# Down quads of a hybrid decoder layer: weight sums on VectorE, another order of ScalarE's copies, decay parameters in pieces

## The chip, the cores and the metric

The kernel runs on one core of a Trainium2 chip. Its metric is the time on the device in microseconds (us); the median of three runs of the kernel before is 2228.3 us (2228.14 to 2229.11). Engines are called TensorE (PE), VectorE (DVE), ScalarE (ACT), GpSimd (POOL) and SyncE (SP), which here issues DMAs.

## The reference

One layer of a decoder is computed for a prompt of 1024 tokens and for 8 sequences of 8 tokens, 1088 columns in all, in fp32:

```python
x = x + 0.5 * swiglu(rmsnorm(x, g_ffn1), w1_gate, w1_up, w1_down)     # ffn1
h = rmsnorm(x, g_mix) @ w_in        # then RG-LRU and sliding-window attention, w_out
x = x + concat([lru_out, attn_out]) @ w_out
x = x + cross_attend(rmsnorm(x, g_xattn), mk, mv, w_cq, w_co)
x = x + 0.5 * swiglu(rmsnorm(x, g_ffn2), w2_gate, w2_up, w2_down)     # ffn2
y = rmsnorm(x, g_final)
# swiglu(x) = (silu(x @ w_gate) * (x @ w_up)) @ w_down, D_MODEL 1024, D_FF 2816
# inside RG-LRU: log_a = -8 * r * softplus(-lam); softplus(-lam) is the "decay parameters" here
```

## The kernel before

Each fp32 product is made of three: an operand is split into a high part (a copy to a shorter format, `hi`) and the rest (`lo = raw - hi`), and TensorE adds hi x hi, hi x lo and lo x hi (lines 913 to 915). ScalarE makes the high parts, VectorE the low ones.

The large products of the two feed-forward blocks are done in *quads*. A quad is a 2 x 2 block product with seven multiplications in place of eight (a Strassen-Winograd scheme): TensorE goes through seven *steps*, 0 to 6, each with its own weights (a piece of the raw weights or a sum of pieces, `sums`) and its own moving operand (a piece of the activations, `act`, or a sum of pieces, `t`). Each block has 32 quads. Quads 0 to 19 make gate and up products. Quads 20 to 31 are the *down quads*: they multiply by the down weights and add 0.5 of the result to `x`. They come in three groups of four: group 0 (quads 20 to 23) sums over 4 pairs of rows, group 1 (24 to 27) over 3, group 2 (28 to 31) over 2. So a step has 24, 18 or 12 matmuls of 272 columns. `KH`, `kh` in the code is this number of pairs. After quad 31 come 24 short tiles of the rest of the down product (L1037 on), whose results VectorE takes into `x` (L2314).

What is done for a quad `u`:

- *Weights of the next quad.* While TensorE works on quad `u`, ScalarE copies the high part of weight `j` of quad `u+1` as soon as step `j` of `u` is done (L1596), and VectorE makes the low part (L2135). Four weights are sums: two additions (s0, s1) before weight 1 is copied, one (s1 anew) after the low part of weight 1, one (s0 anew) after the low part of weight 3. In gate and up quads VectorE makes them (L2118 on, L2140); in down quads GpSimd does (L800 to 824).
- *Evictions.* VectorE takes six results of a quad from PSUM (`quad_ev`, U2, C11, U3, C22, C21, C12 in this order). ScalarE keeps the product of step 0 as `p1` first (L1613). TensorE's step 2 waits for `p1`, its step 4 for U2, its step 6 for C22 of its own quad.
- *Additions to x.* GpSimd adds three of the results to `x` in each down quad (L798).
- *Refills.* The down quads of a group share their seven moving operands, and each group has its own. They are loaded from DRAM over the ones in use (`load_moving`, each as soon as the last quad of the group before has done with it), then copied by ScalarE (`refill_hi`, L1639) and subtracted by VectorE (`refill_lo`, L2221). The first quad of a group (`opens_group`: 20, 24, 28) needs refill `j` for step `j`. Every engine runs its instructions in the order of the program, so the place of each refill among the weight copies and evictions is fixed in `quad`, `quad_tail` and `down_quad`.

In the first block, `lru_parameters` (L2411, 26 instructions on 128x4 elements, each waiting for the one before, with one exponential by ScalarE) stands between VectorE's last eviction and its first take of the short tiles. TensorE can be eight short tiles ahead of VectorE.

Weight 6 of the down quads lies in the memory of `rstd` (`dq_hi6`, `dq_lo6`), which quad 19 still reads; so ScalarE's copy of weight 6 for quad 20 waits until VectorE has finished quad 19 (L1594).

## Time and profile before

| | |
|---|---|
| median of three runs | 2228.3 us |
| the profiled execution | 2233.29 us, its span 2231.5 us |
| TensorE matmuls busy | 2129.9 us, 95% of the span |
| VectorE busy | 1549.9 us, 69% |
| ScalarE busy | 774.5 us, 35% |
| GpSimd busy | 754.5 us, 34% |
| mean granted TensorE clock | 0.983 of full speed |

The down quads of the first block run from about 506 to 720 us of the span, those of the second from about 1954 to 2168. "Idle before" in a row is the time that the engine stood still before this instruction, with what ended it; "issue" means that the profile shows no releaser.

### The profile page before, as it was taken

To read this page: it belongs to the slowest core of one execution; us is meant where nothing else is said; L and a number is where in the kernel's file an instruction comes from. 1 tells how busy PE (TensorE), PEld (TensorE's weight loads), DVE (VectorE), ACT (ScalarE), POOL (GpSimd) and SP (SyncE) were. 2 spreads that over 40 slices of the span, in tenths; PEclk is the share of its full clock that TensorE was granted. 3 is DMA by queue.
4 is the path that set the end of the run, shared out by engine and by line. 5 is a ranking of instruction groups with operands and counts; after the bars stand their busy time and mean duration, and the time that the engine had idled before them with its cause. 6 is when DMAs were issued, how large, how long until landed. Compare 5 with 4: busy or idle time off the path is not lost. (4 is left out here: it accounts for less than half of the span.)

```text
span 2231.5 us, 39345 instructions
## 1 busy us (share of the span) xinstructions
PE 2129.9 (95%) x15452; PEld 2017.5 (90%) x15452; DVE 1549.9 (69%) x2109; ACT 774.5 (35%) x1342; POOL 754.5 (34%) x675
## 2 busy tenths in 40 slices
PE   6899999998998999999999999998999999989998
PEld 6799999998998888877898888988999999989997
DVE  7977767767668678799626155269777777776684
ACT  6422322333324224557402034144223223333332
POOL 1111111114455146768635320521121111244562
PEclk9999999999999999999999999999999999999999
DMA  3322322345423031143411062313223223454322
GB/s 139 108 87 98 118 95 98 116 170 205 148 94 126 19 138 38 68 135 102 173 38 58 19 242 79 129 46 115 80 98 135 78 98 126 175 191 148 108 95 81
DMA packets 69336, 246.31 MB, mean 110 GB/s; under 512 B 8167, under 2 KB 20455, under 8 KB 54119
## 3 DMA queue, kind: packets, MB, share of 16 engines
q1 hardware_dynamic: 66272, 241.38, 29.9%
q10 hardware_dynamic: 2951, 3.35, 0.5%
q8 instruction: 80, 1.31, 0.2%
q14 instruction: 33, 0.27, 0.0%
HBM read 178.41 MB, written 63.51 MB: 108 GB/s over the span
## 5 line engine op out<-in xcount | busy, mean ns | idle before, releaser
L913 PE MATMUL ps<-act_hi,op_hi 128*128 128x272 f32 x1712 | 498.4, 291 | 43.5 <-issue 21.1
L914 PE MATMUL ps<-act_lo,op_hi 128*128 128x272 f32 x1712 | 498.8, 291 | 0.0
L915 PE MATMUL ps<-act_hi,op_lo 128*128 128x272 f32 x1712 | 498.1, 291 | 0.0
L913 PE MATMUL ps<-t_hi,op_hi 128*128 128x272 f32 x1392 | 402.3, 289 | 0.2 <-DVE hid_t L2080 0.2
L915 PE MATMUL ps<-t_hi,op_lo 128*128 128x272 f32 x1392 | 402.1, 289 | 0.0
L914 PE MATMUL ps<-t_lo,op_hi 128*128 128x272 f32 x1392 | 402.0, 289 | 0.0
L781 POOL TENSOR_TENSOR hid_o<-hid_o 128x544 f32<-128x544 f32 x80 | 122.2, 1527 | 799.7 <-DMA hid<-hid_o 636.8
L913 PEld LDWEIGHTS ps<-act_hi,op_hi 128*128 128x128 f32 x1712 | 327.8, 191 | 46.4 <-issue 31.3
L1596 ACT ACTIVATE op_hi<-sums 128x512 fp32r<-128x512 f32 (+2 forms) x232 | 139.0, 599 | 600.4 <-DVE sums L2144 214.5
L914 PEld LDWEIGHTS ps<-act_lo,op_hi 128*128 128x128 f32 x1712 | 327.5, 191 | 0.0
L915 PEld LDWEIGHTS ps<-act_hi,op_lo 128*128 128x128 f32 x1712 | 327.1, 191 | 0.0
L913 PE MATMUL ps<-act_hi,w_hi 128*128 128x288 f32 (+1 forms) x864 | 291.0, 337 | 7.4 <-DVE act_lo L2059 2.0
L915 PE MATMUL ps<-act_hi,w_lo 128*128 128x288 f32 (+1 forms) x864 | 284.5, 329 | 0.0
L913 PEld LDWEIGHTS ps<-t_hi,op_hi 128*128 128x128 f32 x1392 | 263.0, 189 | 0.4 <-issue 0.4
L915 PEld LDWEIGHTS ps<-t_hi,op_lo 128*128 128x128 f32 x1392 | 263.0, 189 | 0.0
L914 PEld LDWEIGHTS ps<-t_lo,op_hi 128*128 128x128 f32 x1392 | 262.4, 189 | 0.0
L914 PE MATMUL ps<-act_lo,w_hi 128*128 128x288 f32 (+1 forms) x792 | 261.0, 330 | 0.0
L754 POOL TENSOR_TENSOR w_hi<-w_raw,ones 128x256 fp32r<-128x256 f32 x148 | 133.8, 904 | 335.3 <-PE ps L915 241.0
L2135 DVE TENSOR_TENSOR op_lo<-sums,op_hi 128x512 fp32r<-128x512 f32 (+2 forms) x232 | 201.5, 869 | 22.7 <-ACT op_hi L1596 22.5
L913 PEld LDWEIGHTS ps<-act_hi,w_hi 128*128 128x128 f32 x864 | 163.6, 189 | 25.5 <-issue 7.8
L915 PEld LDWEIGHTS ps<-act_hi,w_lo 128*128 128x128 f32 x864 | 163.6, 189 | 12.7
L755 POOL TENSOR_TENSOR w_lo<-w_raw,w_hi 128x256 fp32r<-128x256 f32 x172 | 160.6, 939 | 18.0 <-ACT w_hi L1812 6.4
(348 smaller groups left out, 4069.2 us busy)
## 6 DMA issues: line engine op xcount, KB each, us to landing
raw_gu<-in_w_gu SPq DMA_DIRECT2D x40, 1024.0 KB, 5.6
w_raw<-in_w_plain SPq DMA_DIRECT2D x54, 512.0 KB, 3.3
hid_t<-hid_o SPq DMA_DIRECT2D x20, 1088.0 KB, 4.8
hid<-hid_o SPq DMA_DIRECT2D x20, 1088.0 KB, 4.0
raw_dq<-in_w_dq SPq DMA_DIRECT2D x8, 1024.0 KB, 4.8
ck_T<-in_ck SPq DMA_DIRECT2D x8, 1024.0 KB, 6.7
cv_n<-in_cv SPq DMA_DIRECT2D x8, 1024.0 KB, 5.3
act_raw<-hid SPq DMA_DIRECT2D x6, 1088.0 KB, 7.2
```

The costliest lines, as they stand in the source:

```text
L754: steps.done(pool.tensor_tensor(hi[:, r, :], raw[:, r, :], one, ALU.mult))
L755: ins = pool.tensor_tensor(lo[:, r, :], raw[:, r, :], hi[:, r, :].bitcast(F32), ALU.subtract)
L781: pool.tensor_tensor(h[to], h[a], h[b], ALU.subtract).then_inc(f["t_made"], 1)
L913: pe.matmul(out, wh, ah, start=(first and n == 0), stop=False, skip_group_check=goes_on)
L914: pe.matmul(out, wh, al, start=False, stop=False, skip_group_check=goes_on)
L915: ins = pe.matmul(out, wl, ah, start=False, stop=end, skip_group_check=goes_on)
L1596: act.activation(hi, src, ACT.Copy).then_inc(f["w_hi"], 1)
L2135: dve.tensor_tensor(lo, src, hi.bitcast(F32), ALU.subtract).then_inc(f["w_lo"], 1)
```

## The change

- The four weight sums of a down quad move from GpSimd to VectorE (`quad_sums`, `quad_lo`). The two of the next quad stand right behind the low part of weight 6; in quads 20, 24 and 28 they stand behind refill 5.
- ScalarE's refills 4, 5 and 6 stand in the first quad of the group, ahead of the weight copies of steps 0, 1 and 2, and behind `p1`. Before, 4 and 5 stood at the end of the quad before, ahead of `p1`, and 6 behind weight 0. VectorE's refill 3 of group 0 moves into quad 19, its refills 4 to 6 into the first quad.
- Quads 20 and 21 keep weight 6 in the memory that the up quads use (`late()`: the memory of `rstd` serves from quad 22 on). That memory lies in rows 2 and 3 of `x`, so SyncE brings these rows of `x` back behind quad 21.
- The decay parameters are computed in six pieces in quads 21, 22, 23, 25, 26 and 27 of the first block, the exponential at the end of quad 21.

```diff
+    def late(self):
+        return self.i is None and self.n >= QUADS + 2
...
-            hi, lo = (dq_hi, dq_lo) if u.down() else (op_hi, op_lo)
+            hi, lo = (dq_hi, dq_lo) if u.late() else (op_hi, op_lo)
...
                 for n in range(QUADS + 3, ALL_QUADS):
                     load_down(f, dq, n)
+                    if n == QUADS + 3:
+                        sp.wait_ge(f["quad_mm"], upto(f, "quad_mm", STEPS * (QUADS + 2)))
+                        x_again(1)
+                        sp.wait_ge(f["hid_out"], upto(f, "hid_out", 16 * (FI + 1)))
+                        x_again(0)
...
-                for v in range(QUADS - 1, ALL_QUADS):
...
-                        pool.tensor_tensor(s0, raw[:, 1, 0:kh, :], raw[:, 1, kh:2 * kh, :], ALU.add)\
-                            .then_inc(f["w_sum"], 1)
...
+                for v in range(QUADS, ALL_QUADS):
+                    u = Quad(v)
+                    add_part(f, u, 0, 0, 1, u2, U2)
+                    add_part(f, u, 1, 1, 0, p1, U3)
+                    add_part(f, u, 2, 1, 1, p1, C22)
...
                     if j == 0 and u.later():
                         keep_p1(f, u)
+                    if u.opens_group() and j < 3:
+                        refill_hi(f, u.group(), 4 + j)
...
-                    if u.ends_before_group() and j >= 2:
+                    if u.ends_before_group() and 2 <= j < 6:
                         refill_hi(f, u.group() + 1, j - 2)
-                    if u.ends_before_group() and j == STEPS - 1:
-                        refill_hi(f, u.group() + 1, 5)
-                    if u.opens_group() and j == 0:
-                        refill_hi(f, u.group(), 6)
+                    if n == QUADS + 1 and j == STEPS - 1 and f["n"] == 0:
+                        lru_parameters()
...
                 quad_lo(f, u, s, 6)
                 if u.opens_group():
-                    refill_lo(f, g, 5)
+                    refill_lo(f, g, 4)
+                if prepare and not u.opens_group():
+                    quad_sums(f, n, 1 - s)
                 made(1)
...
                 with_p1(u2)
+                if u.opens_group():
+                    refill_lo(f, g, 5)
+                    if prepare:
+                        quad_sums(f, n, 1 - s)
                 low(0)
+                lru_part(f, u.n)
                 if u.opens_group():
                     refill_lo(f, g, 6)
...
             ffn_layer(ffn["ffn1"], "ffn1")
-            lru_parameters()
```

VectorE, first block, quad 24, from the low part of weight 6 to eviction C11. `t_lo` and `act_lo` are refills, `u_103` is the eviction U2, `x<-ps,x` is C11, `sums` are the weight sums. Before:

```order
L2135 TENSOR_TENSOR dq_lo_105<-sums_101,dq_hi_104 128x384
L2221 TENSOR_TENSOR t_lo<-t_raw_127,t_hi 128x1632
L2259 SCALAR_TENSOR_TENSOR u_103<-ps,p_102 128x544
L2135 TENSOR_TENSOR op_lo_74<-raw_dq_109,op_hi_67 128x384
L2221 TENSOR_TENSOR act_lo<-act_raw,act_hi 128x3x544
L2255 SCALAR_TENSOR_TENSOR x<-ps,x 128x544
```

And now:

```order
L2122 TENSOR_TENSOR dq_lo_105<-sums_101,dq_hi_104 128x384
L2240 TENSOR_TENSOR act_lo<-act_raw,act_hi 128x3x544
L2278 SCALAR_TENSOR_TENSOR u_103<-ps,p_102 128x544
L2240 TENSOR_TENSOR t_lo<-t_raw_127,t_hi 128x1632
L2113 TENSOR_TENSOR sums_100<-raw_dq_109 128x384
L2115 TENSOR_TENSOR sums_101<-sums_100,raw_dq_109 128x384
L2122 TENSOR_TENSOR op_lo_74<-raw_dq_109,op_hi_67 128x384
L2240 TENSOR_TENSOR act_lo<-act_raw,act_hi 128x3x544
L2274 SCALAR_TENSOR_TENSOR x<-ps,x 128x544
```

Between U2 and C11 there were one weight and one refill; now there are one weight, two refills and two sums.

ScalarE at the same place, from weight 5 of quad 24 on; `p_102<-ps` is `p1`, `t_hi` and `act_hi` are refills, `op_hi_68<-sums_101` is weight 1 of quad 25. Before:

```order
L1596 ACTIVATE op_hi_72<-raw_dq_108 128x384
L1639 ACTIVATE t_hi<-t_raw_126 128x1632
L1596 ACTIVATE dq_hi_104<-sums_101 128x384
L1639 ACTIVATE act_hi<-act_raw 128x3x544
L1639 ACTIVATE t_hi<-t_raw_127 128x1632
L1613 ACTIVATE p_102<-ps 128x544
L1596 ACTIVATE op_hi_67<-raw_dq_109 128x384
L1639 ACTIVATE act_hi<-act_raw 128x3x544
L1596 ACTIVATE op_hi_68<-sums_101 128x384
```

And now:

```order
L1586 ACTIVATE op_hi_72<-raw_dq_108 128x384
L1609 ACTIVATE t_hi<-t_raw_126 128x1632
L1586 ACTIVATE dq_hi_104<-sums_101 128x384
L1603 ACTIVATE p_102<-ps 128x544
L1609 ACTIVATE act_hi<-act_raw 128x3x544
L1586 ACTIVATE op_hi_67<-raw_dq_109 128x384
L1609 ACTIVATE t_hi<-t_raw_127 128x1632
L1586 ACTIVATE op_hi_68<-sums_101 128x384
L1609 ACTIVATE act_hi<-act_raw 128x3x544
```

`p1` has moved ahead of two refills, and the last refill has moved behind weight 1, which needs the sums.

## Rows read from the trace of the kernel before

**Rows 1.** Order of time, TensorE, first block: start, duration, instruction, idle before it.

```profile
520.09 0.57 PE L913 MATMUL ps<-act_hi,op_hi 128*128 128x272 f32 x1 [7.84 <-issue]
...
608.17 0.36 PE L913 MATMUL ps<-act_hi,op_hi 128*128 128x272 f32 x1 [2.70 <-issue]
...
618.50 0.37 PE L913 MATMUL ps<-act_hi,dq_hi 128*128 128x272 f32 x1 [1.07 <-issue]
...
673.89 0.36 PE L913 MATMUL ps<-act_hi,op_hi 128*128 128x272 f32 x1 [2.51 <-DVE op_lo L2135]
681.97 0.37 PE L913 MATMUL ps<-act_hi,dq_hi 128*128 128x272 f32 x1 [1.83 <-issue]
...
737.64 0.80 PE L913 MATMUL ps<-act_hi,dn_hi 128*128 128x512 f32 x1 [4.44 <-DVE x L2314]
```

**Rows 2.** Windows: width, busy time (x instructions) of each engine, clock, DMA share, GB/s.

```profile
485.00:725.00 240.00, 221.72 (x1718) 219.84 (x1717) 170.73 (x203) 88.75 (x129) 116.71 (x85) 0.97 0.43 155
1960.00:2160.00 200.00, 183.41 (x1419) 181.71 (x1418) 141.27 (x172) 71.52 (x113) 102.65 (x77) 0.97 0.39 137
520.09:525.60 5.51, 5.51 (x25) 5.51 (x26) 5.51 (x5) 2.33 (x2) 4.81 (x2) 0.52 0.68 252
608.17:616.00 7.83, 7.83 (x62) 7.83 (x63) 7.83 (x8) 3.13 (x5) 6.47 (x3) 1.00 0.32 101
682.20:685.60 3.40, 3.40 (x17) 3.40 (x17) 2.68 (x4) 1.14 (x3) 2.49 (x3) 0.53 0.38 154
737.64:743.85 6.21, 6.21 (x15) 4.87 (x16) 5.53 (x15) 3.51 (x8) 0.00 (x0) 0.50 0.00 0
1968.14:1972.70 4.56, 4.56 (x20) 4.56 (x21) 4.56 (x5) 2.33 (x2) 3.85 (x2) 0.51 0.63 217
2122.60:2126.10 3.50, 3.50 (x18) 3.50 (x18) 3.50 (x5) 0.22 (x1) 3.42 (x2) 0.53 1.04 398
```

**Rows 3.** Order of time, ScalarE, start of quad 20.

```profile
515.03 0.63 ACT L1596 ACTIVATE dq_hi<-sums 128x512 fp32r<-128x512 f32 x1 [4.16 <-DVE hid_o L2177]
...
519.39 0.60 ACT L1613 ACTIVATE p<-ps 128x544 f32<-128x544 f32 x1
...
520.41 2.01 ACT L1639 ACTIVATE act_hi<-act_raw 128x2176 fp32r<-128x2176 f32 x1
```

**Rows 4.** Order of time, VectorE, quads 23 and 24.

```profile
595.00 0.72 DVE L2259 SCALAR_TENSOR_TENSOR p<-ps,p 128x544 f32<-128x544 f32 x1 [0.66 <-PE ps L915]
595.64 0.71 DVE L2255 SCALAR_TENSOR_TENSOR x<-ps,x 128x544 f32<-128x544 f32 x1
...
612.36 2.67 DVE L2221 TENSOR_TENSOR act_lo<-act_raw,act_hi 128x1632 fp32r<-128x1632 f32 x1
```

**Rows 5.** Groups by form, VectorE, 485 to 725 us: count, busy us, mean ns, idle.

```profile
L2221 DVE TENSOR_TENSOR t_lo<-t_raw,t_hi 128x2176 fp32r<-128x2176 f32 x3 | 7.3, 2420 | 0.0
L2221 DVE TENSOR_TENSOR t_lo<-t_raw,t_hi 128x1632 fp32r<-128x1632 f32 x3 | 5.5, 1848 | 0.0
L2221 DVE TENSOR_TENSOR t_lo<-t_raw,t_hi 128x1088 fp32r<-128x1088 f32 x3 | 3.8, 1280 | 0.0
...
L2135 DVE TENSOR_TENSOR dq_lo<-sums,dq_hi 128x512 fp32r<-128x512 f32 x4 | 2.7, 684 | 0.0
L2135 DVE TENSOR_TENSOR dq_lo<-sums,dq_hi 128x384 fp32r<-128x384 f32 x4 | 2.2, 544 | 0.0
L2135 DVE TENSOR_TENSOR dq_lo<-sums,dq_hi 128x256 fp32r<-128x256 f32 x4 | 1.6, 412 | 0.0
```

**Rows 6.** Order of time, GpSimd, quad 23.

```profile
595.87 1.36 POOL L798 TENSOR_TENSOR x<-x,p 128x544 f32<-128x544 f32 x1 [4.59 <-DVE p L2259]
```

**Rows 7.** Order of time, ScalarE, quad 24.

```profile
613.39 0.53 ACT L1596 ACTIVATE op_hi<-sums 128x384 fp32r<-128x384 f32 x1 [3.45 <-POOL sums L814]
```

**Rows 8.** Order of time, VectorE, first instruction of the decay parameters.

```profile
723.90 0.16 DVE L2415 TENSOR_SCALAR lrup<-cst 128x4 f32<-128x4 f32 x1
```

**Rows 9.** DMA issues: count, KB each, median us to landing.

```profile
x<-in_x SPq DMA_DIRECT2D x4, 1088.0 KB, 6.3
```

More of the change, by code:

```diff
@@ L246, in half, with parts_of @@
             return row[:, h * TH:(h + 1) * TH].rearrange("p (a n) -> p a n", a=2)
+        def parts_of(u, s):
+            kh = u.pairs()
+            return kh, (raw_dq[kh][s] if u.down() else raw_gu[s]), sums[0][:, 0:kh, :], sums[1][:, 0:kh, :]
         def weight_parts(u, s, j):
-            kh = u.pairs()
-            raw = raw_dq[kh][s] if u.down() else raw_gu[s]
-            hi, lo = (dq_hi, dq_lo) if u.down() else (op_hi, op_lo)
-            s0, s1 = (t[:, 0:kh, :] for t in sums)
+            kh, raw, s0, s1 = parts_of(u, s)
+            hi, lo = (dq_hi, dq_lo) if u.late() else (op_hi, op_lo)
             src = (raw[:, 0, 0:kh, :], s1, raw[:, 0, kh:2 * kh, :], s0, s0, raw[:, 1, kh:2 * kh, :], s1)[j]
@@ L606, in load_ffn, with x_again @@
                 load_down(f, dq, QUADS + 2)
-                for q in DOWN_PAIRS:
-                    if q == 1:
-                        sp.wait_ge(f["quad_mm"], upto(f, "quad_mm", STEPS * QUADS))
-                    if q == 0:
-                        sp.wait_ge(f["hid_out"], upto(f, "hid_out", 16 * (FI + 1)))
+                def x_again(q):
                     i = DOWN_PAIRS.index(q)
@@ L990, in quad @@
                 kh = u.pairs()
-                hi, lo = (dq_hi, dq_lo) if u.down() else (op_hi, op_lo)
+                hi, lo = (dq_hi, dq_lo) if u.late() else (op_hi, op_lo)
                 def read(which, before):
@@ L1593, in quad_hi @@
                     act.wait_ge(f["w_sum"], u.count(4, upto(f, "w_sum", {1: 2, 4: 4, 6: 3}[j])))
-                if j == 6 and u.down() and u.n == QUADS:
+                if j == 6 and u.late() and u.n == QUADS + 2:
                     act.wait_ge(f["hid_f"], upto(f, "hid_f", 2 * NC + 4 * (FI - 1)))
@@ L1614, in keep_p1, with refill_hi @@
                    .then_inc(f["p1_kept"], 1)
+            def refill_hi(f, g, j):
+                act.wait_ge(*refilled(f, g, j))
+                hi, _, raw = operand(j, DOWN_GROUPS[g][1])
+                act.activation(hi, raw, ACT.Copy).then_inc(f["mv_hi"], 1)
             def quad(f, u, s, prepare=True, end=None):
@@ L2135, in quad_lo @@
                 dve.tensor_tensor(lo, src, hi.bitcast(F32), ALU.subtract).then_inc(f["w_lo"], 1)
-                if u.down():
-                    return
                 if j in (2, 3):
@@ L2140, in quad_lo @@
                 if j == 2:
[L2141 to L2142 removed]
+                    dve.tensor_tensor(s1, raw[:, 0, kh:2 * kh, :], s1, ALU.subtract).then_inc(f["w_sum"], 1)
                 if j == 3:
[L2144 to L2145 removed]
+                    dve.tensor_tensor(s0, raw[:, 0, 0:kh, :], raw[:, 1, 0:kh, :], ALU.subtract).then_inc(f["w_sum"], 1)
             def quad_part(f, u, s, which, between=lambda: None):
@@ L2200, in quad @@
                 quad_lo(f, u, s, 6)
-                if prepare and not n.down():
+                if prepare:
                     quad_sums(f, n, 1 - s)
@@ L2301, in down_quad @@
                 add_bank(0, 1, 2)
+                low(5)
                 refill(3)
-                low(5)
-                refill(4)
                 if final:
```

99 lines of the change are left out of this document (39 added, 60 removed).

## The prediction, made before the changed kernel ran

> **What bounds the kernel now.** I looked first at how much of the span each engine is busy (the table): TensorE is far ahead, so a change in the down quads is worth what it does to TensorE's idle time and clock there. Next I read TensorE in order of time through both stretches of down quads and kept only the instructions with idle time ahead of them [rows 1]. The reader is to see that it stands still at fixed places: 7.84 us in quad 20 (ahead of step 2), 2.70 and 1.07 in quad 24 (steps 2 and 6), 2.51 and 1.83 in quad 28 (steps 2 and 6). By the first two windows it idles 240.00 - 221.72 = 18.3 us in the first block and 200.00 - 183.41 = 16.6 in the second [rows 2]; the five waits above make 15.95 of the first, so 2.3 are left for small waits in quads 30 and 31. Third, the clock. After some of these waits TensorE runs at a granted clock near 0.5 (1.2 GHz where full is 2.4): for 5.51 us behind the 7.84, for 3.40 behind the 1.83, for 4.56 and 3.50 at the same places of the second block [rows 2]. At half speed, half of such a stretch is lost: 2.75, 1.7, 2.3, 1.75. Behind the 2.70 in quad 24 the clock stayed at 1.00 [rows 2].
>
> So the down quads cost, above TensorE's own work, 18.3 + 2.75 + 1.7 = 22.75 us in the first block and 16.6 + 2.3 + 1.75 = 20.65 in the second. A third place is the 4.44 us ahead of the ninth short tile, which ends when VectorE takes the first result [rows 1]; VectorE had been on the decay parameters since 723.90 [rows 8]. Behind it 6.21 us run at clock 0.50 [rows 2], 3.1 lost: 7.5 together. All that the change can give back is 22.75 + 20.65 + 7.5 = 50.9 us.
>
> **What goes.** The decay parameters leave that place: 7.5 us gained, in the first block alone. In the quads they are 26 instructions of some 0.2 us (0.16 [rows 8] and the wait for its result), at most six in one quad. Counted as below, a quad of group 1 leaves VectorE 15.75 - 6 x 0.64 - 11 x 0.46 - 2.8 - 0.5 = 3.5 us, and in quad 27 they stand ahead of the refills; I cost them at nothing. If that cover is gone, they cost their 5 us. ScalarE's table load and exponential lie at the end of quad 21, where it is idle most of the time.
>
> Step 2 of quad 20 waited for `p1`. ScalarE made it at 519.39, as the third instruction behind the weight copy at 515.03 that had waited 4.16 us for VectorE to be done with quad 19 [rows 3]. Both causes go: weight 6 is elsewhere, and `p1` stands ahead of refills 4 and 5. In quads 24 and 28 `p1` moves up in the same way. So the step 2 waits go (7.84 + 2.70 + 2.51). What is late next is VectorE: step 6 of the opening quad waits for eviction C22, and all refills, weights and now the sums stand in one row ahead of it.
>
> **The row ahead of C22.** I count from the moment when step 4 of the quad before is done (eviction U3 there, at 595.00 for quad 24) to C22 of the opening quad. For step 6 to start without a wait TensorE leaves this time: its matmuls come 7.83 / 62 = 0.126 us apart [rows 2], so a step takes 3.0, 2.25 or 1.5 us; two steps and six: 8 x 3.0 = 24.0 us for quad 20, 2 x 3.0 + 6 x 2.25 = 19.5 for quad 24, 2 x 2.25 + 6 x 1.5 = 13.5 for quad 28. Test on before: C22 let step 6 go at 618.50, so VectorE took 23.5 us [rows 1, 4]; 23.5 - 19.5 = 4.0, and the measured waits were 2.70 + 1.07 = 3.8. The count holds.
>
> Now the same for the new order in quad 24. On a full VectorE an instruction starts 0.08 us before the end of the one before (595.00 + 0.72 against 595.64 [rows 4]), so I take each duration less 0.08:
>
> - 8 evictions of 0.64: 5.1
> - 6 refills of 1.85 - 0.08 [rows 5]: 10.6
> - 7 weights and 4 sums of 0.54 - 0.08 [rows 5] (a sum on VectorE has the same shape; two inputs, one output): 5.1
> - three waits for its own result just made, 0.1 each: 0.3
> - GpSimd's three additions of 1.36 [rows 6] within the row. VectorE's instructions with both inputs in SBUF get longer beside GpSimd: a refill took 2.67 instead of 1.85 [rows 4, 5]. Each addition starts together with an eviction from PSUM of 0.64 that isn't lengthened, so at least 0.7 each is left; where two follow each other more. Bounds 0 and 3 x 1.36; I take 2.8
> - a new wait for ScalarE. Weight 1 of the next quad needs the sums, which VectorE now makes late; ScalarE's refill 6 stands behind that weight, and VectorE's refill 6 behind ScalarE's. From the sum to that refill: 0.53 [rows 7] + 1.5 (2.01 for four pairs [rows 3], three here), less 0.5 for the one weight that VectorE has in between: 1.6. Before, ScalarE waited for this sum too (3.45 us [rows 7]), but its refills were already through, so nobody waited for it. Bounds 0 and 2.1
>
> Sum 25.5 us, against 19.5: TensorE waits 6.0 us at step 6 of quad 24, where it waited 3.8 in two parts.
>
> Quad 28 in the same way: 5.1 + 6 x 1.20 + 11 x 0.33 + 0.3 + 2.8 + (0.4 + 1.1 - 0.3) = 20.2, against 13.5: 6.7 us. Quad 20: quad 19 has six more elementwise instructions of the same length as an eviction, GpSimd's additions wait for `x` and hold up nothing, and the row starts 0.5 late behind refill 0: 14 x 0.64 + 6 x 2.34 + 11 x 0.60 + 0.3 + 0.5 + (0.6 + 2.0 - 0.6) = 32.4, against 24.0: 8.4 us, some 2 of them ahead of steps 3 and 4. For quads 29 to 31 I keep the 2.3 of before: VectorE gets four sums of 0.33 per quad and loses GpSimd's four beside it; bounds 0 and 4.5.
>
> Idle time in a block: 8.4 + 6.0 + 6.7 + 2.3 = 23.4 us, more than the 18.3 and 16.6 of before. To that the clock: each opening quad now has one wait of about 6 us. The three waits of 4.4 us and more all ended in half clock, worth 2.75, 2.3 and 3.1 (mean 2.7) [rows 1, 2]. Three a block: 8.1. By the Trainium skill's "TensorE: Matmul & The Clock Gate", section "What's actually happening", the slow clock is the default state and activity releases it. By that rule gathering two short waits into one long one is a loss by itself, as quad 24 would pay 2.7 that it does not pay now; the trace agrees, since 2.70 and 1.07 left the clock at 1.00 and 4.44 did not.
>
> SyncE brings rows 2 and 3 of `x` back behind quad 21. Quad 22 needs them after its step 2, 9 us later, and such a transfer lands in 6.3 us [rows 9]: nothing, and 3 us at worst, which quad 22 absorbs.
>
> **The sum.** 23.4 + 8.1 = 31.5 us a block, 63.0 for both, less 50.9: 12.1 us slower. The profiled execution took 2233.29 us, 5.0 more than the median of 2228.3; so the profiled one would be 2245.4, and the median 2240.4. Forecast: 2240.4 us.
>
> **The rivals.**
> 1. *Faster: VectorE is through sooner.* If GpSimd's additions hold up nothing and nobody waits for the sums, the rows are 30.4, 21.1 and 16.2 us, the waits 6.4, 1.6 and 2.7, with no small ones, and only quad 20 loses its clock: 13.4 a block, 26.8 - 50.9 = -24.1: 2204. Halfway there it is some 6 us faster. For it: the sums leave GpSimd, which ran beside VectorE. Against it: the lengthened refill, and two instructions in a fixed order behind the sums. It decides from where C22 of quad 24 ends under 23.5 us after step 4 of quad 23.
> 2. *No change: the port alone.* VectorE's lengthening by GpSimd's sums goes (0.8 in the row above, and 0.9 that it waited for a copy of such a sum), and its rows in order cost no wait of their own: 23.5 - 1.7 + 4 x 0.46 + 0.3 = 23.9, a wait of 4.4 in quad 24 in place of 6.0. With 1.6 less at each of six places: 2240.4 - 9.6 = 2231. The Trainium skill's "SBUF — State Buffer", section "Who interferes with whom", says that a VectorE instruction with two SBUF inputs and GpSimd shut each other out for a whole instruction. By that rule the move of the sums frees VectorE as much as it loads it. The trace agrees on the lengthening (2.67 for 1.85), but the additions stay on GpSimd.
> 3. *No change: the clock holds* in quads 24 and 28. Then 4 x 2.7 = 10.8 less: 2229.6. Against it: three of three waits over 4.4 us.
> 4. *Slower still:* in group 2 VectorE has more work than the 10.5 us of a quad (6 x 0.64 + 11 x 0.33, two splits of the last weights of over 1.1, additions: some 12), and 1.5 more wait in each of quads 29 to 31, plus the decay parameters in quads 22 to 27, 2 x 4.5 + 3: 2252.
>
> **How the numbers follow.** Forecast 0.57 (its own range 2234 to 2248), rival 1 0.13, rival 2 0.10, rival 3 0.07, rival 4 0.13. What this kernel's measurement can tell from no change is about 0.2%, 4.5 us: faster is below 2223.8, slower above 2232.8. Faster: rival 1 and a little of 2, 0.15. Within: most of rivals 2 and 3, 0.13. Slower: 0.72. The range takes in rivals 2 and 3 and half of rival 4: 2227 to 2252.
>
> **What would show it.** In the new profile the idle time ahead of step 2 in quads 20, 24 and 28 is gone; one wait of 5 to 8 us stands ahead of step 6 in quads 24 and 28 and one of about 6 in quad 20, released by VectorE's `x<-ps,x`; the clock is near 0.5 behind each; VectorE waits 1 to 2 us for ScalarE's last refill in each of these quads; ScalarE idles many microseconds for VectorE's sums; and the 4.44 us ahead of the ninth short tile is gone. The forecast is wrong if step 6 waits under 4 us, or if the clock stays at 1.00.

## The result and the profile after

The changed kernel takes 2246.08 us (median of 4 runs, 2242.69 to 2247.45), the kernel before 2228.7 (4 runs, 2228.14 to 2229.65): a ratio of 1.0073, 95% interval 1.0057 to 1.0089. It is slower by 0.7%, as forecast, and by more than forecast: 2240.4 was said, and 2246.1 lies within the range of 2227 to 2252. All medians and ratios here are of fast runs, so one slow execution of e7 (6272.86 us) and one of e8 (7984.77 us) are in none. The profiled execution of after took 2246.07 us, 12.8 more than that of before (2233.29); the sum had said 12.1 for this difference. In places it went like this (first matmul of each, from the start of the span):

| place | before | after | difference | forecast, by the sum |
|---|---|---|---|---|
| first short tile of block 1 | 720.24 | 728.71 | +8.5 | 31.5 - 22.75 = +8.75 |
| first matmul behind the feed-forward block | 776.64 | 777.61 | +1.0 | +1.25 (7.5 less) |
| the last of the opening up tiles, block 2 | 1523.8 | 1526.2 | +2.4 | |
| first short tile of block 2 | 2166.4 | 2179.4 | +13.0, so 10.6 within the quads | 31.5 - 20.65 = +10.85 |
| span | 2231.5 | 2244.3 | +12.8 | +12.1 |

The engines' totals of after, from its page (busy time, share of the span, instructions):

```profile
PE 2134.0 (95%) x15452; PEld 2020.2 (90%) x15452; DVE 1602.5 (71%) x2205; ACT 774.4 (35%) x1342; POOL 642.0 (29%) x579
```

These totals tell nothing of the loss: VectorE has 53 us more and GpSimd 113 less, and TensorE's share stands at 95% in both. It is in TensorE's order of time, the view of [rows 1]. These are instructions of block 1 that had idle time ahead of them, but for one of 0.20 in quad 28 and the small ones behind 689.94 (start, duration, engine, line and operands, then the idle time and what ended it):

```profile
515.82 0.36 PE L903 MATMUL ps<-t_hi,op_hi 128*128 128x272 f32 x1 [0.75 <-DVE t_lo L2240]
...
520.75 0.36 PE L903 MATMUL ps<-act_hi,op_hi 128*128 128x272 f32 x1 [1.67 <-DVE u L2278]
...
533.65 0.57 PE L903 MATMUL ps<-act_hi,op_hi 128*128 128x272 f32 x1 [6.65 <-DVE x L2274]
...
621.89 0.57 PE L903 MATMUL ps<-act_hi,dq_hi 128*128 128x272 f32 x1 [6.32 <-DVE x L2274]
...
677.15 0.36 PE L903 MATMUL ps<-act_hi,op_hi 128*128 128x272 f32 x1 [0.21 <-ACT p L1603]
...
681.22 0.37 PE L903 MATMUL ps<-act_hi,op_hi 128*128 128x272 f32 x1 [0.38 <-issue]
...
689.94 0.56 PE L903 MATMUL ps<-act_hi,dq_hi 128*128 128x272 f32 x1 [5.46 <-DVE x L2274]
```

The 7.84, 2.70 and 2.51 us ahead of step 2 [rows 1] are gone; in quad 28 a wait of 0.21 is all that is left there. In their place three waits stand ahead of step 6, all released by VectorE's eviction C22 (`x<-ps,x`): 6.65, 6.32 and 5.46. Block 2 repeats them within 0.02: 6.66, 6.33, 5.46. The 4.44 us ahead of the ninth short tile have no row any more.

Behind each of the three the clock is near half. These are stretches of after from the start of those waits' matmuls (length; TensorE, weight load, VectorE, ScalarE, GpSimd busy with instructions; then the granted clock):

```profile
533.65:537.80 4.15, 4.15 (x18) 4.15 (x19) 3.99 (x4) 1.01 (x2) 2.50 (x2) 0.50 0.01 4
621.89:626.70 4.81, 4.81 (x21) 4.81 (x22) 4.23 (x5) 1.29 (x3) 2.30 (x2) 0.51 0.01 3
689.94:695.00 5.06, 5.06 (x22) 5.06 (x23) 4.99 (x8) 1.03 (x3) 2.17 (x2) 0.51 0.00 0
```

That is 1.2 GHz of 2.4, and half of each stretch is lost: 2.1, 2.4 and 2.5 us (the same in block 2). Where [rows 2] had the clock at 1.00 in quad 24 it is 0.51 now.

VectorE in the changed kernel around quad 24, in the view of [rows 4], from eviction U3 of quad 23 (596.05) to C22 of quad 24 (621.07):

```profile
596.05 0.72 DVE L2278 SCALAR_TENSOR_TENSOR p<-ps,p 128x544 f32<-128x544 f32 x1 [0.19 <-PE ps L905]
...
597.32 1.37 DVE L2122 TENSOR_TENSOR op_lo<-sums,op_hi 128x384 fp32r<-128x384 f32 x1
598.72 1.61 DVE L2128 TENSOR_TENSOR sums<-raw_dq 128x384 f32<-128x384 f32 x1
...
602.65 0.55 DVE L2122 TENSOR_TENSOR op_lo<-sums,op_hi 128x384 fp32r<-128x384 f32 x1
...
610.63 1.85 DVE L2240 TENSOR_TENSOR t_lo<-t_raw,t_hi 128x1632 fp32r<-128x1632 f32 x1
...
612.98 1.60 DVE L2115 TENSOR_TENSOR sums<-sums,raw_dq 128x384 f32<-128x384 f32 x1
...
616.62 1.86 DVE L2240 TENSOR_TENSOR act_lo<-act_raw,act_hi 128x1632 fp32r<-128x1632 f32 x1 [1.58 <-ACT act_hi L1609]
...
621.07 0.71 DVE L2274 SCALAR_TENSOR_TENSOR x<-ps,x 128x544 f32<-128x544 f32 x1
```

The row is 25.7 us long (596.05 to 621.78) where the count said 25.5, against 19.5 that TensorE leaves. Each of its terms can be read off: the new wait for ScalarE's refill 6 is 1.58 (1.6 said), and of the instructions with both inputs in SBUF three are lengthened beside GpSimd's additions, by 0.82, 1.06 and 1.05 over the 0.55 of the row at 602.65: 2.9 (2.8 said). Not everything that runs beside an addition is lengthened: the refill at 610.63 keeps its 1.85, and the addition beside it takes 3.38 us where [rows 6] had 1.36.

ScalarE at the same time, and then GpSimd:

```profile
614.61 0.53 ACT L1586 ACTIVATE op_hi<-sums 128x384 fp32r<-128x384 f32 x1 [6.09 <-DVE sums L2115]
615.05 1.55 ACT L1609 ACTIVATE act_hi<-act_raw 128x1632 fp32r<-128x1632 f32 x1
```

```profile
610.79 3.38 POOL L809 TENSOR_TENSOR x<-x,u 128x544 f32<-128x544 f32 x1 [10.88 <-DVE u L2278]
```

ScalarE stands idle for 6.09 us until VectorE has made the sum (its refills were through in [rows 7], so the same kind of wait cost nothing there), copies weight 1, and only then copies refill 6, at 615.05. VectorE gets it at 616.62. The Trainium skill's "SBUF — State Buffer", section "Who interferes with whom", says that a VectorE instruction with two SBUF inputs contends with a GpSimd instruction that reads SBUF, and that one with at most one SBUF input, outside its two-port modes, doesn't. The trace agrees: 1.37, 1.61 and 1.60 for 0.55 beside the additions, and the eviction from PSUM at 621.07, which overlaps the addition at 621.23, keeps its 0.71.

### The profile page after: what moved, and what is told of

It reads as the page before. It is cut to its first block and busy times, and to the rows that moved or that the text cites. A ratio compares the mean times of both kernels' runs of the same rounds, so it can differ in the third digit from the quotient of the medians.

```text
span 2244.3 us, 39353 instructions
## 1 busy us (share of the span) xinstructions
PE 2134.0 (95%) x15452; PEld 2020.2 (90%) x15452; DVE 1602.5 (71%) x2205; ACT 774.4 (35%) x1342; POOL 642.0 (29%) x579
## 5 line engine op out<-in xcount | busy, mean ns | idle before, releaser
L903 PE MATMUL ps<-act_hi,op_hi 128*128 128x272 f32 x1744 | 508.5, 292 | 35.4 <-DVE x L2274 13.3
L904 PE MATMUL ps<-act_lo,op_hi 128*128 128x272 f32 x1744 | 509.0, 292 | 0.0
L905 PE MATMUL ps<-act_hi,op_lo 128*128 128x272 f32 x1744 | 507.9, 291 | 0.0
L903 PEld LDWEIGHTS ps<-act_hi,op_hi 128*128 128x128 f32 x1744 | 334.8, 192 | 39.0 <-issue 36.0
L904 PEld LDWEIGHTS ps<-act_lo,op_hi 128*128 128x128 f32 x1744 | 334.0, 191 | 0.0
L905 PEld LDWEIGHTS ps<-act_hi,op_lo 128*128 128x128 f32 x1744 | 333.7, 191 | 0.0
L2122 DVE TENSOR_TENSOR op_lo<-sums,op_hi 128x512 fp32r<-128x512 f32 (+2 forms) x236 | 188.2, 798 | 1.1
L905 PEld LDWEIGHTS ps<-act_hi,w_lo 128*128 128x128 f32 x864 | 163.1, 189 | 12.6
```

The costliest lines, as they stand in the source:

```text
L903: pe.matmul(out, wh, ah, start=(first and n == 0), stop=False, skip_group_check=goes_on)
L904: pe.matmul(out, wh, al, start=False, stop=False, skip_group_check=goes_on)
L905: ins = pe.matmul(out, wl, ah, start=False, stop=end, skip_group_check=goes_on)
L2122: dve.tensor_tensor(lo, src, hi.bitcast(F32), ALU.subtract).then_inc(f["w_lo"], 1)
```

## The experiments

The theory under test: TensorE's step 6 waits for C22, and C22 comes when VectorE's row in the opening quad is through; what stands in that row (the sums, the wait for ScalarE, the weights of the next quad) makes the loss. The chief rival: the loss is the clock's alone, or only one of the parts is at fault. "Clock loss" below is TensorE's busy time times (1 - granted clock), summed over the stretches at low clock. Idle time and clock loss are given for blocks 1 and 2, and they are of the one profiled execution; the time is the median.

| kernel | us | ratio to before, interval | idle in the down quads | clock loss there |
|---|---|---|---|---|
| before | 2228.7 | | 18.2, 16.6 | 4.4, 3.9 |
| after | 2246.08 | 1.0073, 1.0057 to 1.0089 | 23.6, 23.6 | 7.0, 7.0 |
| e1 | 2236.51 | 1.0034, 1.0021 to 1.0047 | 20.4, 20.4 | 6.8, 6.8 |
| e2 | 2236.08 | 1.0031, 1.0019 to 1.0043 | 18.8, 19.9 | 6.3, 6.5 |
| e3 | 2222.38 | 0.9971, 0.9960 to 0.9981 | 16.7, 16.6 | 4.2, 3.7 |
| e4 | 2216.93 | 0.9942, 0.9920 to 0.9964 | 13.7, 14.0 | 0, 1.7 |
| e5 | 2211.62 | 0.9923, 0.9905 to 0.9941 | 12.6, 12.4 | 0, 1.7 |
| e6 | 2215.01 | 0.9944, 0.9926 to 0.9961 | 12.9, 13.9 | 1.7, 1.6 |
| e7 | 2219.47 | 0.9958, 0.9944 to 0.9972 | 12.4, 13.2 | 6.1, 4.6 |
| e8 | 2230.79 | 1.0006, 0.9996 to 1.0016 | 19.1, 19.2 | 7.7, 7.6 |
| e12 | 2233.22 | 1.0016, 1.0006 to 1.0026 | 17.6, 18.8 | 6.3, 6.3 |

**e1: the sums back on GpSimd.** The whole change, but the four sums of a down quad on GpSimd as before:

```diff
-                for v in range(QUADS, ALL_QUADS):
-                    u = Quad(v)
-                    add_part(f, u, 0, 0, 1, u2, U2)
...
+                for v in range(QUADS - 1, ALL_QUADS):
+                    u, n = Quad(v), Quad(v + 1)
+                    prepare = n.n < ALL_QUADS
...
+                        pool.tensor_tensor(s0, raw[:, 1, 0:kh, :], raw[:, 1, kh:2 * kh, :], ALU.add)\
+                            .then_inc(f["w_sum"], 1)
```

> The changed kernel with the four sums of each down quad back on GpSimd; everything else stays. Theory (VectorE's row ahead of C22): the row of quad 24 gets 4 x 0.46 + 0.3 us shorter, less what GpSimd's sums lengthen in it; ScalarE's last refill still stands behind weight 1 and so behind sums made late. Step 6 waits some 5 us in quad 24 (6.3 in the changed kernel), some 4 in quad 28 (5.5) and 6 in quad 20 (6.7), the clock falls behind each: 4 to 5 us less per block, 2237 us. Rival (the shared port is what costs; the sums on VectorE relieve it): waits as long as or longer than in the changed kernel, 2246 us or more.

Measured: 2236.51 us, 9.6 under the changed kernel. The waits at step 6 are 6.32 (6.65 in after), 4.82 (6.32) and 3.87 (5.46). TensorE of e1:

```profile
619.13 0.57 PE L924 MATMUL ps<-act_hi,dq_hi 128*128 128x272 f32 x1 [4.82 <-DVE x L2299]
...
684.49 0.57 PE L924 MATMUL ps<-act_hi,dq_hi 128*128 128x272 f32 x1 [3.87 <-DVE x L2299]
```

The idle time falls by 3.2 us a block and the clock loss hardly at all, so these two account for 6.8 us. The two profiled executions are 12.1 apart, not 9.6 as the medians (2246.07 and 2233.94): outside the down quads TensorE lost another 3.7 us less to the low clock in e1's (10.0 for 13.7), which the sums do not explain. The kernel stays slower than before: the sums are one part of the cost and not the whole.

**e2: ScalarE's refill 6 ahead of weight 1.** The sums stay on VectorE; only ScalarE's order differs:

```diff
-                    if u.opens_group() and j < 3:
-                        refill_hi(f, u.group(), 4 + j)
+                    if u.opens_group() and j < 2:
+                        for k in ((4,), (5, 6))[j]:
+                            refill_hi(f, u.group(), k)
```

> The changed kernel with ScalarE's refill 6 moved ahead of weight 1 of the next quad (behind refill 5), nothing else. Theory: VectorE's waits of 1.2 to 2.0 us for that refill go, and with them as much of the wait ahead of step 6 in each of the six opening quads: 5.0, 4.7 and 4.5 us in place of 6.7, 6.3 and 5.5; the clock still falls. 1.5 x 6 = 9 us less: 2237 us. Rival (the wait for the refill is hidden, the row is set by port contention or by the data's arrival): 2246 us, waits at step 6 as before.

Measured: 2236.08 us, 10.0 under the changed kernel. The waits at step 6 are 4.82, 4.66 and 4.22 in block 1: less by 1.8, 1.7 and 1.2, 4.7 in all. That is what VectorE's wait for `act_hi` came to in after, as the view of the waits has it for 485 to 730 us (who waited for whom, us in total, times, longest):

```profile
DVE act_lo L2240 <- ACT act_hi L1609: 4.7, 3, 2.0
```

One position of one copy, with the sums where they are, costs as much as what e1 got by moving them. In block 2 quad 20 waits 5.99, since VectorE's C11 then waits for `x` from DRAM, of which e6 tells more.

**e3: the decay parameters alone.** The kernel before, with only this part of the change:

```diff
             ffn_layer(ffn["ffn1"], "g_ffn1")
-            lru_parameters()
...
                 low(0)
+                lru_part(f, u.n)
```

> The kernel before with the decay parameters alone moved into quads 21 to 27 as in the change; sums, refills and weight 6 as before. Theory: the 4.44 us ahead of the ninth short tile and the half clock behind it (3.1 us) go, the small instructions in the quads cost nothing: 7.5 us faster than before, 2221 us. Rival (they lengthen the row of quads 24 and 28, where GpSimd's sums share the port): part of it is paid back there, 2224 to 2228 us, and the waits in quads 24 and 28 of the first block are longer than in those of the second.

Measured: 2222.38 us, 6.3 under before. No row stands ahead of the ninth short tile, and the waits in the quads are those of [rows 1], so the 26 instructions cost nothing there: the cover that the prediction named holds.

```profile
519.86 0.57 PE L913 MATMUL ps<-act_hi,op_hi 128*128 128x272 f32 x1 [7.85 <-issue]
...
681.57 0.37 PE L913 MATMUL ps<-act_hi,dq_hi 128*128 128x272 f32 x1 [0.30 <-issue]
```

One row differs from [rows 1]: step 6 of quad 28 waited 1.83 there and 0.30 here. It comes back below.

**e4: C22 ahead of the weights.** e2, and VectorE's low parts 0 to 2 of the next quad with three sums moved behind C22 in quads 20, 24 and 28:

```diff
                 add_bank(0, 0, 0)
-                low(1)
+                if not u.opens_group():
+                    low(1)
...
                 add_bank(1, 1, 2)
+                if u.opens_group():
+                    low(0)
+                    quad_sums(f, n, 1 - s)
+                    low(1)
+                    low(2)
```

> The changed kernel with refill 6 early on ScalarE (as in the run with that alone) and, in quads 20, 24 and 28, VectorE's weights 0 to 2 of the next quad and three of its sums moved behind eviction C22; refill 6 stands behind refill 5. Theory (all that stands ahead of C22 sets step 6, and what is moved is needed only later): the row is 3 x 0.46 + 3 x 0.46 + 1.6 = 4.4 us shorter in quad 24, the waits at step 6 fall to 1 to 2.5 us, waits of 1 to 2.5 come up in quads 21, 25 and 29 (steps 1 and 2, for weights 0 to 2 and p1), the clock stays at full speed in most: 16 us of idle time per block, 2208 to 2214 us, faster than both kernels. Rival (VectorE has no room later either): the waits only move into the quads behind and the clock falls there; 2235 us or more.

Measured: 2216.93 us, 19.2 under e2 and 5.5 under e3, somewhat over the 2208 to 2214 expected. This is the test of the prediction's middle step: nothing was made faster, VectorE does the same work, and the wait at step 6 of quad 24 goes from 4.66 to 0.68 because the work stands on the other side of C22. What of it comes back is late weights in the quads behind: 1.51 at 619.77. In block 1 no wait of the down quads lost the clock. TensorE of e4, and then VectorE's C11 of quad 20 in both blocks:

```profile
529.39 0.36 PE L903 MATMUL ps<-act_hi,op_hi 128*128 128x272 f32 x1 [2.50 <-issue]
...
611.18 0.36 PE L903 MATMUL ps<-act_hi,dq_hi 128*128 128x272 f32 x1 [0.68 <-issue]
...
619.77 0.36 PE L903 MATMUL ps<-act_hi,op_hi 128*128 128x272 f32 x1 [1.51 <-ACT p L1603]
...
674.44 0.37 PE L903 MATMUL ps<-act_hi,dq_hi 128*128 128x272 f32 x1 [1.05 <-issue]
```

```profile
527.30 0.72 DVE L2275 SCALAR_TENSOR_TENSOR x<-ps,x 128x544 f32<-128x544 f32 x1 [2.09 <-DMA x<-in_x]
...
1965.62 0.72 DVE L2275 SCALAR_TENSOR_TENSOR x<-ps,x 128x544 f32<-128x544 f32 x1 [3.29 <-DMA x<-x_keep]
```

**e5: e4 with the sums on GpSimd.** The edit of e1 on top of e4.

> The kernel of e4 (ScalarE's refill 6 ahead of weight 1; on VectorE the refills ahead of the weights, C22 ahead of weights 0 to 2) with the weight sums of the down quads on GpSimd again, as before. Theory (the row ahead of C22 sets the wait at step 6, and what it holds is already small in e4): the sums now lie behind C22, so taking them from VectorE shortens no long wait; it takes 4 x 0.33 us from each of quads 29 to 31, where e4 waits 4.0 us a block in small pieces, and gives back the lengthening of VectorE's two-input instructions beside GpSimd. I expect 1 to 3 us a block less than e4: 2211 to 2215 us. Rival A (the sums on VectorE cost what e1 showed them to cost in the changed kernel, 2246.1 - 2236.5 = 9.6 us, wherever they stand): 2207. Rival B (GpSimd's sums beside the weights lengthen VectorE as much as they free it): 2217, as e4.

Measured: 2211.62 us, ratio 0.9923: the fastest kernel here, 17 us under before. Against e4 it is 5.3 less by the medians. That is within what was expected (1 to 3 us a block, 2211 to 2215) and less than rival A's 9.6; the intervals of the two overlap by 0.0021, so the size is loose. The idle time fell by 1.1 and 1.6 us, and the clock loss in the down quads is the same, so 2.7 us of the 5.3 stand there; outside them e5's profiled execution lost 2.4 us less to the low clock than e4's, and whether the sums have a part in that is not shown. TensorE of e5:

```profile
610.32 0.37 PE L924 MATMUL ps<-act_hi,dq_hi 128*128 128x272 f32 x1 [1.70 <-DVE x L2300]
...
672.34 0.36 PE L924 MATMUL ps<-act_hi,dq_hi 128*128 128x272 f32 x1 [1.59 <-issue]
```

So the sums' place on GpSimd costs 1.02 and 0.54 more at step 6 (0.68 and 1.05 in e4) and gives it back in the other quads.

**e6: work in the wait for `x`.** e4, but in quad 20 weight 0 and two sums stand ahead of C11 again:

```diff
+                    if g == 0:
+                        low(0)
+                        quad_sums(f, n, 1 - s)
```

> The kernel of e4, but in quad 20 alone weight 0 and the two first sums of quad 21 stand ahead of C11 again, where VectorE waited 2.09 and 3.29 us for the transfer of x. Theory (that wait is by the transfer and not by VectorE's own work, so work put into it is free): VectorE's wait for x shrinks by about 1.9 us, the 0.87 us wait in quad 21 goes, the waits in quad 20 stay as in e4 (0.74, 1.68, 2.5): 0.5 to 1 us a block less than e4, 2215 to 2216. Rival (the row ahead of C22 is still what counts, and the three instructions lengthen it): the wait at step 6 of quad 20 grows from 2.5 to 4.4, the clock falls behind it, 3 to 4.5 us a block more: 2223 to 2226.

Measured: 2215.01 us. VectorE's wait for `x` is down to 0.18 and 1.25 us (2.09 and 3.29 in e4), the 0.87 us wait in quad 21 is gone, and step 6 of quad 20 waits 2.51, not 4.4. So the rival falls: in quad 20 it is the transfer of `x` that sets C22, and three instructions fit into it for nothing. The gain of 1.9 us by the medians isn't larger than the spread (e4 0.9920 to 0.9964, e6 0.9926 to 0.9961), so as a time it isn't shown.

**e7: weight 6 and the order of `x` alone.** e3 with the part that lets ScalarE copy weight 6 of quad 20 without waiting for quad 19:

```diff
+    def late(self):
+        return self.i is None and self.n >= QUADS + 2
...
-            hi, lo = (dq_hi, dq_lo) if u.down() else (op_hi, op_lo)
+            hi, lo = (dq_hi, dq_lo) if u.late() else (op_hi, op_lo)
```

> The kernel of e3 (before, with the decay parameters in pieces) and one more part of the change: weights of quads 20 and 21 lie where the first feed-forward's weights lay, so weight 6 of quad 20 needs no wait for quad 19, and SyncE brings x in the changed order. The sums stay on GpSimd and the order of VectorE and ScalarE is that of before. Theory (VectorE's row ahead of C22 sets the end of quad 20, whatever step the wait stands at): the 7.85 us ahead of step 2 of quad 20 shrink to 3 to 4.5, and come back at steps 4 and 6, 3 to 4 us in all, so that the waits of the quad stay within 1.5 us of before; the time is that of e3 or a few us less by the clock: 2218 to 2223 us. Rival (ScalarE's late p1 was the whole cause of the 7.85, as the prediction's text on what goes can be read): 4 us and the clock behind them go in each block: 2210 to 2213.

Measured: 2219.47 us. TensorE of e7:

```profile
515.71 0.57 PE L921 MATMUL ps<-act_hi,op_hi 128*128 128x272 f32 x1 [3.56 <-issue]
...
531.57 0.36 PE L921 MATMUL ps<-act_hi,op_hi 128*128 128x272 f32 x1 [1.11 <-issue]
...
605.22 0.36 PE L921 MATMUL ps<-act_hi,op_hi 128*128 128x272 f32 x1 [2.69 <-issue]
```

The time lies where the theory put it, but its statement on the waits was wrong: quad 20 now waits 3.56 + 1.11 = 4.7 us instead of 7.85, so 3.2 of the wait really go and don't come back at step 6. The clock takes a part of that back: losses of 6.1 and 4.6 us against 4.2 and 3.7 in e3. Neither theory had the two halves right.

**e8: ScalarE's order of before.** The whole change, but refills 4 and 5 ahead of `p1` at the end of the quad before, and refill 6 behind weight 0. Refill 6 is as early as in e2; what differs is that `p1` is late again, so that each opening quad has two waits instead of one:

```diff
-                    if u.opens_group() and j < 3:
-                        refill_hi(f, u.group(), 4 + j)
...
+                    if u.ends_before_group() and j == STEPS - 1:
+                        refill_hi(f, u.group() + 1, 5)
+                    if u.opens_group() and j == 0:
+                        refill_hi(f, u.group(), 6)
```

> The changed kernel with ScalarE's refills in the order of before: refills 4 and 5 ahead of p1 at the end of the quad before an opening quad, refill 6 behind weight 0. All else as changed. To be compared with e2, which has refill 6 equally early and p1 first. Theory (the waits of a quad sum to what VectorE's row leaves, and ScalarE's order only sets where they stand): a wait of 1.3 to 2.1 us comes back ahead of step 2 in quads 20, 24 and 28, and step 6 waits that much less than in e2 (4.82, 4.66, 4.22 there), the sum within 0.7 us of e2 in each quad; if gathering two waits into one costs the clock, as the prediction says of quad 24, the half clock of e2 is gone in quads 24 and 28: 2230 to 2236 us. Rival (p1 first gains by itself, since step 2 is then never late): 1.3 to 2.1 us more in each of six quads than e2, 2244 to 2248.

Measured: 2230.79 us, ratio 1.0006. TensorE of e8:

```profile
606.35 0.36 PE L903 MATMUL ps<-act_hi,op_hi 128*128 128x272 f32 x1 [1.72 <-issue]
...
618.35 0.36 PE L903 MATMUL ps<-act_hi,dq_hi 128*128 128x272 f32 x1 [2.75 <-issue]
...
674.99 0.36 PE L903 MATMUL ps<-act_hi,op_hi 128*128 128x272 f32 x1 [2.20 <-ACT p L1603]
...
684.55 0.57 PE L903 MATMUL ps<-act_hi,dq_hi 128*128 128x272 f32 x1 [3.31 <-DVE x L2276]
```

In quad 24 the waits sum to 4.47 (4.66 in e2), in quad 20 to 1.37 + 1.06 + 4.85 = 7.3 (7.2 in e2), in quad 28 to 2.20 + 3.31 = 5.5 (5.0 in e2): the order of ScalarE moves the waits between the steps and hardly changes their sum, as the theory says (within 0.7 us). Rival: fallen. But the clock isn't saved by splitting: behind the 2.75 of quad 24 e8 loses 1.7 us in both blocks. e2's one wait there lost 3.0 in block 1 and 1.6 in block 2. So the split may cost less clock, but not nothing.

**e9, e10, e11: three kernels profiled again** (one execution each). e9 is the kernel before, unchanged:

> The kernel before, unchanged, profiled a second time. It tests the step of the prediction that took 5.0 us off the sum because the profiled execution (2233.29 us) was 5.0 above the median. Theory (that execution lost more TensorE clock than others at places outside the down quads; the waits of the down quads are the same in every execution): the TensorE waits in the down quads come back within 0.1 us (7.84, 2.70, 1.07, 2.51, 1.83), and the time differs from 2233.29 by what is lost at low clock; at 2228 about 19 us in all where the first profile lost 24. Rival (the waits themselves vary from execution to execution): the waits differ by several microseconds in sum.

Measured: 2227.74 us. TensorE in e9, quads 20 to 28 (the last two rows are quad 28):

```profile
519.72 0.56 PE L913 MATMUL ps<-act_hi,op_hi 128*128 128x272 f32 x1 [7.84 <-issue]
...
607.49 0.36 PE L913 MATMUL ps<-act_hi,op_hi 128*128 128x272 f32 x1 [2.71 <-issue]
...
617.83 0.36 PE L913 MATMUL ps<-act_hi,dq_hi 128*128 128x272 f32 x1 [1.07 <-issue]
...
673.24 0.36 PE L913 MATMUL ps<-act_hi,op_hi 128*128 128x272 f32 x1 [2.51 <-DVE op_lo L2135]
...
681.32 0.36 PE L913 MATMUL ps<-act_hi,dq_hi 128*128 128x272 f32 x1 [0.30 <-issue]
```

The windows behind these last two waits:

```profile
673.24:677.50 4.26, 4.26 (x23) 4.26 (x24) 4.26 (x7) 1.21 (x2) 3.30 (x2) 0.65 0.99 380
681.32:686.00 4.68, 4.68 (x37) 4.68 (x38) 3.96 (x6) 1.96 (x5) 2.74 (x3) 1.00 0.52 200
```

Four of the five waits repeat within 0.01. The fifth doesn't: step 6 of quad 28 waits 0.30, where the first profile had 1.83 [rows 1]. The two windows say why. Here the clock fell behind step 2's wait, ahead of step 6 (1.7 us lost; the mean clock of the window is 0.65); the slow matmuls gave VectorE the time, and step 6 hardly waited. In the first profile the clock held (1.00 between 673.89 and 681), step 6 waited 1.83, and the clock fell behind that, 1.7 more. One quad thus costs 1.5 us more or less by the moment at which the clock falls. The low-clock losses sum to 22.4 us in e9 and 25.2 in the first profile, not to the 19 that was expected: of the 5.5 us between the two executions 2.8 are clock and 1.5 this wait. The first profile has both cases in itself: in its block 2 the clock fell behind step 2's wait (the 3.50 us at 2122.60 in [rows 2]), and step 6 waited 0.29.

e10 is e8 again, e11 is e2 again:

> The kernel of e8 (ScalarE's refill order of before in the changed kernel), profiled a second time. Its profiled execution of 2235.34 us was the longest of its ten; the median is 2231.8. Open is whether waits of 1.7 and 2.75 us in quad 24 keep the clock where e2's one wait of 4.66 loses it: the first profile lost 1.7 behind the 2.75 in both blocks. Theory (waits between 2.5 and 3.7 us end in half clock in some executions and not in others, those above 4 always): quad 24 or 28 shows at least one place without a loss, and the time is 2228 to 2233. Rival (they lose the clock always, as in the first profile): 1.7 in both quads 24 again, and a lower time comes from elsewhere.

> The kernel of e2 (ScalarE's refill 6 ahead of weight 1 in the changed kernel), profiled a second time, beside the second profile of e8's kernel. Theory (a wait above 4 us always ends in half clock): a low clock behind all six waits of 4.2 to 6.0 us again, 12 to 16 us lost in both blocks, time 2233 to 2239. Rival (the clock behind them varies as it does behind the short ones): at least one of the six without a loss.

Measured: e10 2227.75 us, e11 2235.76. In e11 the six waits of 4.22 to 5.94 us all ended at low clock, 5.9 and 7.0 us lost: as expected. In e10 the 2.73 and 2.74 of quad 24 lost the clock again, so of the two readings the rival's holds for that quad, and the lower time came from quad 28. TensorE of e10 in quad 28, and the windows behind its two waits:

```profile
674.32 0.36 PE L903 MATMUL ps<-act_hi,op_hi 128*128 128x272 f32 x1 [2.20 <-ACT p L1603]
...
683.86 0.37 PE L903 MATMUL ps<-act_hi,dq_hi 128*128 128x272 f32 x1 [1.75 <-issue]
```

```profile
674.32:678.50 4.18, 4.18 (x22) 4.18 (x23) 4.15 (x6) 1.21 (x2) 2.13 (x1) 0.63 1.03 408
683.86:690.00 6.14, 6.14 (x49) 6.14 (x50) 6.04 (x10) 2.24 (x7) 2.19 (x2) 1.00 0.16 45
```

In e8 quad 28 had waits of 2.20 and 3.31 and lost 3.0 us behind the second; here the clock fell between the two, and they are 2.20, 1.75 and a loss of 1.7: 8.5 us against 5.65, in both blocks, for the same program. That makes 5.7 us, where e8's profile (2235.34) and e10 are 7.6 apart. Other places differ both ways: behind the same wait of quad 20 e8 lost 3.0 and 2.9, e10 1.7 and 1.7, and outside the down quads e10 lost 4.3 more. Low clock ahead of a wait that VectorE sets costs next to nothing (here 1.7 lost and 1.56 less to wait), low clock behind it costs its full half. The Trainium skill's "TensorE: Matmul & The Clock Gate", section "What's actually happening", says that what watches the activity runs freely and isn't started with the kernel. By that the same waits meet it differently in each execution; e8 and e10 agree.

That also bears on e8's 5.3 us under e2 at nearly the same idle time: a kernel whose waits are split has places where the clock can fall ahead of the second. Two executions of each are too few to call this the cause.

**e12: e1 and e2 together.**

> The changed kernel with the edits of e1 and e2 together: the weight sums of the down quads on GpSimd, and ScalarE's refill 6 ahead of weight 1. e1 gave 9.6 us and e2 10.0 us under the changed kernel. In e1 VectorE still waits 5.3 us a block for ScalarE's refill (the sum is late from GpSimd too). Theory (the two are separate terms of VectorE's row: e1 takes the sums out, e2 the wait for ScalarE): the gains add, 2246.1 - 9.6 - 10.0 = 2226.5 us, within 3 us, so about the time of before or just under it; step 6 of quad 24 waits about 4.8 - 1.6 = 3.2 us, that of quad 28 about 2.7, quad 20 about 4.5. Rival (both edits remove the same wait, ScalarE's copy behind a late sum): only a little under e1 and e2, 2233 to 2236 us, with step 6 of quad 24 still above 4.2.

Measured: 2233.22 us. The gains don't add: 12.9 us where the two alone make 19.6. The time and step 6 of quad 24 (4.26 us) are the rival's, but not its reason, for VectorE's wait for ScalarE is gone: 0.4 us in block 1 where e1 had 5.3. VectorE of e12 in quad 24, and then GpSimd, show what came in its place:

```profile
608.32 2.04 DVE L2266 TENSOR_TENSOR t_lo<-t_raw,t_hi 128x1632 fp32r<-128x1632 f32 x1
610.28 1.37 DVE L2146 TENSOR_TENSOR op_lo<-raw_dq,op_hi 128x384 fp32r<-128x384 f32 x1
611.57 3.02 DVE L2266 TENSOR_TENSOR act_lo<-act_raw,act_hi 128x1632 fp32r<-128x1632 f32 x1
```

```profile
608.72 2.52 POOL L825 TENSOR_TENSOR sums<-sums,raw_dq 128x384 f32<-128x384 f32 x1
611.19 1.68 POOL L809 TENSOR_TENSOR x<-x,u 128x544 f32<-128x544 f32 x1
```

Refill 6 is early now and takes 3.02 us for 1.85; the refill and the weight ahead of it take 2.04 and 1.37, as in e1 (2.03 and 1.37). What it runs beside is GpSimd's addition to `x` at 611.19, which is late because GpSimd has made two sums first. In e1 VectorE stood idle for ScalarE at that moment, from 612.70 to 614.33, beside the addition at 612.24, and its refill then took 1.86:

```profile
614.33 1.86 DVE L2265 TENSOR_TENSOR act_lo<-act_raw,act_hi 128x1632 fp32r<-128x1632 f32 x1 [1.64 <-ACT act_hi L1630]
```

So a third term, this lengthening of 1.17 us, was hidden behind the wait that e2 removes. In quad 24 it makes up what is missing: with both gains step 6 would have waited 4.82 - 1.66 = 3.16 us, and it waited 4.26. Quad 28 is the same: the refill there takes 2.46 us in e12 and 1.29 in e1, and step 6 waits 3.77 where both gains would leave 2.6. In quad 20 nothing is missing.

## Why the prediction was right, and what in it was not

**What goes.** Right. Step 2 waits no more in quads 20, 24 and 28 beyond 0.21 us, and the decay parameters gave back 8.5 - 1.0 = 7.5 us as said; e3 shows them alone, 6.3 by the medians.

**The row ahead of C22.** Right as the mechanism, and in quads 24 and 28 in size: 6.3 for the 6.0 forecast, and 6.25 (5.46 and three small ones) for 6.7. Two experiments change the row and nothing else: a copy that VectorE no longer waits for (e2: 1.7 less in quad 24), and weights behind C22 (e4: 4.0 less than e2). Quad 20 has 9.07 for 8.4: the 0.75 and 1.67 ahead of steps 3 and 4 are the "some 2" of the text, the 6.65 is 0.3 over it. Quads 29 to 31 have 1.91 for 2.3. The sum of a block is 23.6 us for 23.4.

**Rows 2 and 3 of `x`.** The step asked when *these* rows are back, and they cost nothing. It didn't look at the other pair: two transfers issued together in quad 20, of which the additions only were said to wait. In e4 C11 itself waits for them, 2.09 and 3.29 us. In the changed kernel the wait for ScalarE hides it (VectorE is at its C11 only at 529.26).

**The clock.** Right that all three opening quads run at 1.2 GHz behind their wait; the price was 14.0 us in both blocks for 16.2. The reason given, that short waits keep the clock and long ones lose it, was too simple. Of waits of 3.3 us and more in the down quads every one in all profiles ended at low clock. Those of 2.2 to 2.75 us go either way: 2.70 in quad 24 of before kept it in both executions, 2.69 in block 1 of e7 (605.22) didn't, nor 2.73 to 2.75 in e8 and e10; 2.50 in e4 kept it, 2.51 in e6 didn't. The prediction's own rows spoke against the rule: the 1.83 in quad 28 lost the clock, and the 3.50 us at low clock in block 2, which the prediction puts at the same place, stand behind the 2.51 of step 2 and not behind step 6, whose wait was 0.29 there. So quad 24 did pay for the gathering (2.4 where it paid nothing), but splitting is no cure, as e8 shows (1.7).

**From the profiled execution to the median.** This step failed. The sum gave +12.1 against a profile of 2233.29, and the profiles differ by 12.8; then 5.0 were taken off because before's profile lay 5.0 above its median. After's profile lay on its median, so the medians are 17.4 apart. Part of the 5.0 was also used twice. The first profile of before paid 1.5 us in quad 28 and 1.4 behind the ninth short tile (3.1 lost there, 1.7 in e9) that e9 didn't pay. These 3 us are in the 50.9 "that can be given back" *and* in the 5.0. From the median with what e9 shows, the sum is 2228.3 + 63.0 - 47.9 = 2243.4. The rest, 2.7 us, is within the spread of the four runs of after, and no run here settles it.

**The rivals.** Rival 1 and 2 needed C22 early; the row was 25.7 us, not 21 to 24. What rival 2 says of the port can be weighed by e1 and e12. In quad 24, with refill 6 early, VectorE's row from U3 to C22 takes 24.1 us with the sums on it (e2, 593.41 to 617.49) and 24.0 with the sums on GpSimd (e12, 593.40 to 617.42): without the sums VectorE is lengthened by 3.5 us instead of 2.9 and waits 1.3 for ScalarE. With refill 6 late it is 25.7 (after) and 24.6 (e1, 594.42 to 619.02). Over all quads GpSimd is still the better place, by 9.6 us in e1, and by 2.9 between e2 and e12, where the intervals overlap by 0.0007 and the idle time is 1.2 and 1.1 less. The move of the sums to VectorE thus costs its row there 1.1 us or nothing, by what GpSimd's addition runs beside, and on the port rival 2 was nearly right; what it left out is VectorE's wait for ScalarE's refill 6. Rival 3 (the clock holds) fell. Rival 4 (VectorE overfull in group 2) fell: quads 29 to 31 wait less than before.
